# Choosing of tokens by rows of expert and eighth of a sequence: fused compare and count, clamped candidates, lists through 32-row matmuls

### What does this kernel compute?

```python
def expert_choice(xn, w_router, w_gate, w_up, w_down):
    ...
    cap = EC_CAPACITY_FACTOR * t // N_EXPERTS
    aff = jax.nn.softmax((xt @ w_router).astype(jnp.float32), axis=-1)
    g, idx = lax.top_k(aff.T, cap)
    xe = xt[idx]
    hdn = jax.nn.silu(jnp.einsum('ecd,edf->ecf', xe, w_gate)) * jnp.einsum('ecd,edf->ecf', xe, w_up)
    ye = jnp.einsum('ecf,efd->ecd', hdn, w_down)
    ye = ye * g[..., None].astype(ye.dtype)
    y = jnp.zeros_like(xt).at[idx.reshape(-1)].add(ye.reshape(-1, shp[-1]))
    return y.reshape(shp)

def encoder(x, mem, ...):
    ...
        x = x + o @ w_out[l]
        x = x + expert_choice(rmsnorm(x, g_ffn[l]), w_router[l], w_gate[l], w_up[l], w_down[l])
    return rmsnorm(x, g_final)
```

### What was edited?

`choose_phase` is rewritten; its removed lines are those of the listing above and are left out here. The affinities are turned so that a row (partition) holds one expert's values in one eighth of a sequence, 256 values in two groups for the long sequence and 128 in one for the short one. The 30 bits of a value are split into two numbers of 15 bits. A round of the threshold search is now: per sequence, one VectorE instruction that compares and counts along the row, one matmul with one column that sums the eight rows of an expert (and scales the difference from the wanted number by 2^32), and one VectorE instruction that clamps this sum between the two next candidates; one more makes those two candidates for both sequences. The rounds are 30 as before, 15 for each half, and written out with no loop. Positions come from prefix scans along the rows. A slot is read out as a count: for each expert, matmuls over its group of 32 rows bring the running counts of the row that holds the slot, and VectorE or ScalarE count how many are below the slot's number. No list goes through DRAM; the constants come as one input of 128 x 631 (`pick`) beside `ident`.

```diff
...
+    CE = P // NE
+    ROUNDS = BITS // 2
+    TOP = float(1 << 15)
+    tiles = (slice(0, 2), slice(2, 3))
...
+        def col(name, n=None):
+
+            at, width = PICK[name]
+            return pick[:, at:at + width] if n is None else pick[:, at + n:at + n + 1]
...
+            @block.gpsimd
+            def _(pool):
+                pool.wait_ge(s["masked"], 1)
+                nc.gpsimd.tensor_copy(low[:], low_i[:]).then_inc(s["low_set"], 1)
+
+            @block.scalar
+            def _(act):
+                act.wait_ge(s["loaded"], 32)
+                nc.scalar.activation(same[:], col("same"), ACT.Copy).then_inc(s["consts_set"], 1)
+                nc.scalar.activation(below[:], col("below"), ACT.Copy).then_inc(s["consts_set"], 1)
+                nc.scalar.activation(bases[:].rearrange("p g e -> p (g e)"), col("bases"), ACT.Copy).then_inc(s["consts_set"], 1)
+                act.wait_ge(s["run_set"], 2)
+                for j in range(4):
+                    nc.scalar.activation(runs_of[:, j, :], run[:].rearrange("p g c -> p (g c)"), ACT.Copy, scale=col("lane", j))\
+                        .then_inc(s["lanes_set"], 1)
+                for e in range(NE):
+                    act.wait_ge(s["expert_ps"], e + 1)
+                    ge(act, s["signed"], e - 1)
+                    nc.scalar.activation(sign[:, e % 2, :], ps_a[:, e % RE, 0:P], ACT.Sign, bias=col("middle"), scale=-1.0,
+                                         accum_out=signs[:, e:e + 1]).then_inc(s["signed"], 1)
...
+                bits = ps_x[:, 0:3 * P].bitcast(I32)
+                dve.wait_ge(s["turned"], 1)
+                nc.vector.tensor_scalar(high_i[:].rearrange("p g c -> p (g c)"), bits, ROUNDS, None, ALU.arith_shift_right)\
+                    .then_inc(s["shifted"], 1)
+                nc.vector.tensor_scalar(low_i[:].rearrange("p g c -> p (g c)"), bits, (1 << ROUNDS) - 1, None, ALU.bitwise_and)\
+                    .then_inc(s["masked"], 1)
+                dve.wait_ge(s["shifted"], 1)
+                nc.vector.tensor_scalar(high[:], high_i[:], TOP, None, ALU.mult).then_inc(s["high_set"], 1)
+                dve.wait_ge(s["loaded"], 32)
+                dve.wait_ge(s["cand_set"], 1)
+                nc.vector.tensor_tensor(ends[:], cand[:].rearrange("p (q one) -> p q one", one=1).broadcast_to([P, 2, 2]),
+                                        col("steps")[:, 0:2].rearrange("p (one b) -> p one b", one=1).broadcast_to([P, 2, 2]),
+                                        ALU.add).then_inc(paired[0], 1)
+
+                def mark(data, seq, r):
+                    ge(dve, moved[seq], r)
+                    ge(dve, summed[seq], r)
+                    n = tiles[seq]
+                    nc.vector.tensor_scalar(junk[seq][:, 0:n.stop - n.start, :], data[:, n, :], cand[:, seq:seq + 1],
+                                            col("start", seq), ALU.is_ge, ALU.add, accum_out=hits[:, seq:seq + 1])\
+                        .then_inc(hit[seq], 1)
+
+                def move(seq, r):
+                    dve.wait_ge(summed[seq], r + 1)
+                    dve.wait_ge(paired[0], r + 1)
+                    nc.vector.scalar_tensor_tensor(out=cand[:, seq:seq + 1], in0=ps_n[seq][:, 0:1], scalar=ends[:, seq, 0:1],
+                                                   in1=ends[:, seq, 1:2], op0=ALU.min, op1=ALU.max).then_inc(moved[seq], 1)
+
+                def pair(r):
+                    for seq in range(2):
+                        dve.wait_ge(moved[seq], r)
+                    nc.vector.tensor_tensor(ends[:], cand[:].rearrange("p (q one) -> p q one", one=1).broadcast_to([P, 2, 2]),
+                                            col("steps")[:, 2 * r:2 * r + 2].rearrange("p (one b) -> p one b", one=1)
+                                            .broadcast_to([P, 2, 2]), ALU.add).then_inc(paired[0], 1)
+
+                dve.wait_ge(s["high_set"], 1)
+                mark(high, 0, 0)
+                mark(high, 1, 0)
+                for r in range(ROUNDS):
+                    for seq in range(2):
+                        move(seq, r)
+                        if r + 1 < ROUNDS:
+                            mark(high, seq, r + 1)
+                    if r + 1 < ROUNDS:
+                        pair(r + 1)
...
+                nc.vector.tensor_scalar(found[:, 0, :], cand[:], -TOP / 2, None, ALU.add).then_inc(s["found_set"], 1)
+                dve.wait_ge(s["found_set"], 1)
+                for seq in range(2):
+                    nc.vector.tensor_scalar(near[:, tiles[seq], :], high[:, tiles[seq], :], found[:, 0, seq:seq + 1], -TOP,
+                                            ALU.subtract, ALU.max).then_inc(s["clipped"], 1)
+                nc.vector.memset(cand[:], TOP / 2).then_inc(s["cand_set"], 1)
+                dve.wait_ge(s["low_set"], 1)
+                dve.wait_ge(s["clipped"], 2)
+                dve.wait_ge(s["cand_set"], 2)
+                for seq in range(2):
+                    nc.vector.scalar_tensor_tensor(out=near[:, tiles[seq], :], in0=near[:, tiles[seq], :], scalar=TOP,
+                                                   in1=low[:, tiles[seq], :], op0=ALU.min, op1=ALU.add).then_inc(s["near_set"], 1)
...
+                for which, op, done in ((0, ALU.is_gt, s["split_gt"]), (1, ALU.is_equal, s["split_eq"])):
+                    for seq in range(2):
+                        nc.vector.tensor_scalar((gt, eq)[which][:, tiles[seq], :], near[:, tiles[seq], :], found[:, 1, seq:seq + 1],
+                                                0.0, op, ALU.add, accum_out=sizes[:, which, seq:seq + 1]).then_inc(done, 1)
+                dve.wait_ge(s["sizes_ps"], 1)
+                nc.vector.scalar_tensor_tensor(out=need[:], in0=ps_n[0][:, 0:2], scalar=-2.0 ** -32, in1=col("caps"),
+                                               op0=ALU.mult, op1=ALU.add).then_inc(s["need_set"], 1)
...
+                for seq in range(2):
+                    n = (tiles[seq].stop - tiles[seq].start) * P
+                    at = lambda x: x[:, tiles[seq], :].rearrange("p g c -> p (g c)")
+                    nc.vector.tensor_tensor_scan(at(e_run), at(eq), need[:, seq:seq + 1].broadcast_to([P, n]), offs[:, 1, seq:seq + 1],
+                                                 ALU.add, ALU.min).then_inc(s["e_set"], 1)
+                    nc.vector.tensor_tensor_scan(at(g_run), at(gt), at(gt), offs[:, 0, seq:seq + 1], ALU.add, ALU.max)\
...
+                    nc.vector.tensor_tensor(run[:, tiles[seq], :], e_run[:, tiles[seq], :], g_run[:, tiles[seq], :], ALU.add)\
+                        .then_inc(s["run_set"], 1)
...
+                for g, (x0, x1, n) in enumerate(((begin[:, 0:1], run[:, 0, P - 1:P], 2 * P), (run[:, 0, P - 1:P], run[:, 1, P - 1:P], 2 * P),
+                                                 (begin[:, 1:2], run[:, 2, P - 1:P], P))):
+                    nc.vector.tensor_scalar(after[:, g, 0:n], col("slots")[:, 0:n], x0, None, ALU.is_ge).then_inc(s["after_set"], 1)
+                    dve.wait_ge(s["after_set"], g + 1)
+                    nc.vector.scalar_tensor_tensor(out=holds[:, g, 0:n], in0=col("slots")[:, 0:n], scalar=x1, in1=after[:, g, 0:n],
+                                                   op0=ALU.is_lt, op1=ALU.mult).then_inc(s["holds_set"], 1)
+                for e in range(NE):
+                    dve.wait_ge(s["expert_ps"], e + 1)
+                    ge(dve, s["counted"], 2 * (e - 1) + 2)
+                    for j in range(2):
+                        nc.vector.tensor_scalar(less[:, j, :], ps_e[:, e % RE, j, :], col("slot", j), 0.0, ALU.is_le, ALU.add,
+                                                accum_out=count[:, j, e:e + 1]).then_inc(s["counted"], 1)
+                dve.wait_ge(s["bases_ps"], 1)
+                dve.wait_ge(s["counted"], 2 * NE)
+                base = ps_b[:, 0:3 * NE].rearrange("p (j e) -> p j e", e=NE)
+                nc.vector.tensor_tensor(slots[:, 0:2, :], count[:], base[:, 0:2, :], ALU.add).then_inc(s["slots_set"], 1)
...
             @block.tensor
             def _(pe):
+                pe.wait_ge(s["loaded"], 32)
+                pe.wait_ge(s["arranged"], 2)
+                for g in range(3):
+                    x_ = nc.tensor.transpose(ps_x[:, g * P:(g + 1) * P], turn[:, g, :, :].rearrange("p e c -> p (e c)"), ident[:])
+                x_.then_inc(s["turned"], 1)
+                pe.wait_ge(s["consts_set"], 3)
+                for r in range(2 * ROUNDS):
                     for seq in range(2):
+                        pe.wait_ge(hit[seq], r + 1)
+                        ge(pe, moved[seq], r)
+                        nc.tensor.matmul(ps_n[seq][:, 0:1], same[:], hits[:, seq:seq + 1], start=True, stop=True).then_inc(summed[seq], 1)
+                pe.wait_ge(s["split_gt"], 2)
+                pe.wait_ge(s["split_eq"], 2)
+                for seq in range(2):
+                    pe.wait_ge(moved[seq], 2 * ROUNDS)
```

(152 more changed lines are left out.)

128 lines of the change are left out of this document (2 added, 126 removed).

### What does the profiler show before the change?

One profiled execution on the slowest core, in us unless ns is written; L12 is line 12 of the kernel. 1 busy time (PEld: TensorE's weight loads), 2 busy tenths in 40 slices (PEclk: granted clock), 3 DMA queues, 4 the chain that ended last, 5 costly groups with the idle time before them and its releaser, 6 DMA issues. The chain is left out here.

```text
span 3671.1 us, 58503 instructions
## 1 busy us (share of the span) xinstructions
PE 3377.0 (92%) x22261; PEld 3095.1 (84%) x22261; DVE 1684.9 (46%) x3608; ACT 1375.3 (37%) x2881; POOL 508.4 (14%) x477
## 2 busy tenths in 40 slices
PE   5999999997899996999629999999999999999996
PEld 2888888886788885888519999999999999999996
DVE  3554444553566665555363333333333333333454
ACT  4333333333567764333103333333333333333443
POOL 0111111112211111222000111100111110011122
PEclk8999999998899998999659999999999999999998
DMA  5111111116443334554115554444454453445675
GB/s 192 46 49 49 54 54 51 48 45 196 151 102 101 115 99 136 180 179 174 55 40 177 151 159 150 150 127 149 150 161 149 151 150 121 155 150 156 208 253 193
DMA packets 338091, 474.85 MB, mean 129 GB/s; under 512 B 23776, under 2 KB 251744, under 8 KB 337760
## 3 DMA queue, kind: packets, MB, share of 16 engines
q1 hardware_dynamic: 319312, 403.93, 34.3%
q0 software_dynamic: 18576, 68.03, 6.7%
HBM read 360.21 MB, written 111.67 MB: 129 GB/s over the span
## 5 line engine op out<-in xcount | busy, mean ns | idle before, releaser
L1863 DVE TENSOR_TENSOR exp_w_lo<-exp_stage,exp_w_hi 128x2048 fp32r<-128x2048 f32 x192 | 440.1, 2292 | 674.4 <-ACT exp_w_hi L1797 669.7
L1797 ACT ACTIVATE exp_w_hi<-exp_stage 128x2048 fp32r<-128x2048 f32 x192 | 366.6, 1909 | 139.9 <-DMA exp_stage<-in_w_gate 133.9
L1970 PE MATMUL exp_ps_g<-exp_xT_hi,exp_w_lo 128*128 128x384 f32 x1024 | 351.0, 343 | 22.3 <-issue 20.5
L1970 PE MATMUL exp_ps_g<-exp_xT_hi,exp_w_hi 128*128 128x384 f32 x1024 | 350.3, 342 | 0.0
L1970 PE MATMUL exp_ps_g<-exp_xT_lo,exp_w_hi 128*128 128x384 f32 x1024 | 350.3, 342 | 0.0
L1970 PE MATMUL exp_ps_u<-exp_xT_hi,exp_w_hi 128*128 128x384 f32 x1024 | 346.0, 338 | 0.0
L1970 PE MATMUL exp_ps_u<-exp_xT_lo,exp_w_hi 128*128 128x384 f32 x1024 | 345.9, 338 | 0.0
L1970 PE MATMUL exp_ps_u<-exp_xT_hi,exp_w_lo 128*128 128x384 f32 x1024 | 345.8, 338 | 0.0
L922 ACT ACTIVATE att_prob<-att_prob,att_o 128x256 f32<-128x256 f32 (+1 forms) x576 | 265.0, 461 | 177.5 <-DVE att_o L955 177.5
L896 PEld LDWEIGHTS att_ps_o<-att_v,att_probT 128*128 128x128 f32 x1920 | 228.9, 194 | 51.7 <-ACT att_probT L930 45.1
L1741 POOL DMA_INDIRECT scratch_y<-exp_ye,route_slots x45 | 97.0, 2155 | 1227.8 <-ACT exp_ye L1835 1218.3
(11 more groups left out here) (286 smaller groups left out, 7733.7 us busy)
## 6 DMA issues: line engine op xcount, KB each, us to landing
exp_stage<-in_w_gate SPq DMA_DIRECT2D x128, 512.0 KB, 4.4
exp_stage<-in_w_up SPq DMA_DIRECT2D x128, 512.0 KB, 4.5
exp_stage<-in_w_down SPq DMA_DIRECT2D x128, 512.0 KB, 4.5
mix_o<-scratch_o SPq DMA_DIRECT2D x72, 264.0 KB, 3.0
att_v<-scratch_v SPq DMA_DIRECT2D x64, 256.0 KB, 4.0
scratch_xn<-mix_xn SPq DMA_DIRECT2D x24, 520.0 KB, 3.1
prj_x<-in_x SPq DMA_DIRECT2D x24, 512.0 KB, 3.3
att_v<-scratch_v SPq DMA_DIRECT2D x192, 64.0 KB, 2.1
```

Of the source, the lines that this page charges most:

```text
L1797: nc.scalar.activation(w_hi[:, m % RW, :, :], stage[:, m % RS, :, :], ACT.Copy).then_inc(s["w_hi_sb"], 1)
L1863: nc.vector.tensor_tensor(w_lo[:, m % RW, :, :], stage[:, m % RS, :, :], w_hi[:, m % RW, :, :].bitcast(F32), ALU.subtract).then_inc(s["w_l ...
L1970: x_ = nc.tensor.matmul(ps[:, f, 0:S], a[:, m % RW, k, f * P:(f + 1) * P], b[:, k, :], start=(n == 0), stop=(n == 3 * KC - 1))
```

### How long did it take before?

| | |
|---|---|
| median of 3 runs | 3671.95 us (3671.79 to 3673.77) |
| the profiled execution: its time, its span | 3672.87 us, 3671.1 us |
| granted TensorE clock, mean of the span | 0.957 |
| PE busy | 3377.0 us (92%) |
| DVE busy | 1684.9 us (46%) |
| ACT busy | 1375.3 us (37%) |
| granted clock from 1780 us to 1920 us | 0.50 |
| PE, DVE, ACT busy from 1780 us to 1880 us | 33.84, 54.72, 1.75 us |

### What was predicted before the run?

The prediction took latency, not work, to bound the choosing stage, wholly on the path. Start 6.5, rounds 40.5, halves 2, positions 8, lists 12 and end 1 us sum to 70 us, 52.5 us less: 3619 us, range 3606 to 3636 us.

### Faster or slower?

Run time went down by 1.2%.

The kernel after the change takes 3629.01 us (median of 4 runs, 3621.21 to 3630.97), the kernel before 3672.86 us beside it (4 runs, 3671.79 to 3674.25). The ratio is 0.9879, with a 95% interval of 0.9867 to 0.9891: faster by 1.2%, 43.9 us. On a second chip the same kernel took 3623.71 us against 3669.82 us, ratio 0.9873 (0.9857 to 0.989).

What follows compares the result with a forecast made beforehand.

Steps and rivals of the forecast that it cites:

- all of the stage is on the path: Choosing stage, alone between two barriers: all its 122.5 us count, with the mixing before and experts behind unchanged.
- latency, not work, bounds the stage: Choosing stage of the kernel before, 122.5 us: its time was said to be set by latency rather than work.
- the gain is a sum over parts in series: Choosing stage: start, rounds, splits with scans and holding rows, and lists add up to 70 us, 52.5 us less than before.
- the matmul and the hop to it hide behind the other sequence's compare: Each threshold-search round: the summing matmul and the hop to it add no time, hidden behind the other sequence's compare.
- a round takes 1.35 us: Threshold search: 1.35 us a round with the waits, 40.5 us for 30, against 2.02 us for the one shown before.
- the change of halves: Threshold search, switching between the two 15-bit halves: 2 us on top of the 40.5 us for 30 rounds.
- start 6.1 us for 6.5: Start of the stage: the same 4 us as before and about 2.5 us of turning and splitting, 6.5 us.
- positions 7.6 for 8: Splits, scans and holding rows after the rounds: about 8 us, from some twenty operations of 0.2 to 0.6 us.
- lists 13.5 for 13: Reading out 16 experts at about 0.75 us each, 12 us, and 1 us to end; that pace was among the least sure.
- the 0.63 us that the plain pair took before: Each round: the two compares, now with a fused count no row priced, keep about 0.63 us of the pair before.
- the three small operations: Each round on VectorE: three small operations at about 0.2 us replace three others.
- The rival, a kernel of 3685 us: Rounds: 60 fused compares and counts each 1.1 us over the assumption add 66 us, giving 3685 us; slower given 0.02.

### Why was the prediction right, and what it mis-sized?

**What made the kernel faster.** The stage that chooses the tokens fell from 122.5 us to 75.4 us in the traces, 47.2 us, of which 43.9 us show in the medians. It stands alone between two barriers, with TensorE at a granted clock of 0.50 in both kernels. The lists gave 25.2 us (38.64 to 13.47 us), the 30 rounds 16.3 us (64.56 to 48.27 us, of which about 4.1 us are a loop that was written out, by its trace; no run took out the loop alone), ties and positions 7.8 us (15.34 to 7.57 us); the start took 2.1 us more. Before, the lists cost three one-hot operations on VectorE for each of 24 tiles, at 1.27 us a tile, and then 8 us of copies and a trip through DRAM; now each of 16 experts costs 0.75 us and nothing leaves the chip's own memories.

**That all of the stage is on the path: right.** With the lists read out three times instead of once, the stage grew by 24.3 us and the kernel by 24.0 us on the same chip (3647.67 us against 3623.71 us). Set against the kernel before on the same chip, every variant says the same but one:

| kernel | its stage shorter by | its median shorter by |
|---|---|---|
| new | 47.2 us | 43.9 us |
| new, second chip | 47.5 us | 46.1 us |
| ten matmuls for each sum | 46.4 us | 45.2 us |
| compare and count apart | 34.2 us | 33.2 us |
| rounds of before put back | 28.6 us | 30.7 us |
| lists read out three times | 23.2 us | 22.2 us |
| lists read out twice | 35.3 us | 43.8 us |

The last one is off by 8.5 us. Its trace is shorter before and behind the stage, where its code is that of the new kernel, and why is open.

**That latency, not work, bounds the stage: true of the rounds before, not of the rest.** In the rounds before VectorE was busy 56% of the time (36.12 of 64.56 us). In the ranks it was busy 85% (12.98 of 15.34 us) and in the lists 86% (33.36 of 38.64 us), and these two parts gave 33 of the 47.2 us: there VectorE was rid of work (46.34 us before, 17.34 us after). The sum did not use the statement. In the new rounds VectorE is busy 88% of the time, so they too are bound by its own instructions, and that is why the price of the fused form counts in full.

**That the gain is a sum over parts in series: right.** With the rounds of before and their loop put back into the new kernel, the rounds took 64.5 us again, the stage 93.9 us, and the kernel 3639.15 us, still 0.9913 of the kernel before. So positions and lists carry their part by themselves.

**That the matmul and the hop to it hide behind the other sequence's compare: right.** With ten matmuls for each sum, TensorE's part of a sum went from 0.19 us to 0.43 us and a round stayed at 1.56 us; the kernel took 3624.59 us.

**That a round takes 1.35 us: wrong, it takes 1.56 us.** This is the term that was mis-sized. The rounds and the change of halves were put at 42.5 us and took 48.3 us, 5.8 us more; the other parts came out within 0.5 us each (start 6.1 us for 6.5, positions 7.6 for 8, lists 13.5 for 13). The reading out took the 0.75 us an expert that it was put at, of which the prediction had been unsure. In the positions two of the four prefix scans took 0.73 and 0.75 us, above the 0.2 to 0.6 us allowed for an operation; others made up for it. The stage was put at 70 us and took 75.4 us. The prediction let the two compares, now with a count, keep the 0.63 us that the plain pair took before. They take up VectorE for 0.79 us a round, from 0.46 us for 256 columns and 0.33 us for 128. The durations tell why. Without a count the compare takes 352 ns for 256 columns and 285 ns for 128, 0.52 ns a column. With it, it takes 539 and 404 ns, 1.05 ns a column, so it runs at half the pace. A second instruction of 85 ns, the read of the accumulator, comes with each. The remaining 0.05 us a round is in the three small operations: each held the next up for about 0.26 us (clamp to compare, ends to clamp), where 0.2 us and a share of the waits had been allowed.

The Trainium skill, in "SBUF — State Buffer", section "Who interferes with whom", names `tensor_scalar` among the instructions that can enter the modes which use both read ports, "not the form that also writes out its accumulator". The two slopes above, 0.52 ns a column without the count and 1.05 ns with it, agree. The Trainium skill says in "VectorE: DVE Perf Modes", section "Two Vector instructions with no wait between them", that an operation that writes out its accumulator is two instructions; the trace shows the second as a row of its own, of 85 ns.

**Was the fused form still right to take?** Yes. With compare and count as two instructions, the rounds took 61.3 us instead of 48.3 us and the kernel 3636.61 us. Half pace in one instruction beats full pace and then a reduce of 422 ns. Of the 16.3 us that the rounds gained, 13.1 us go once the fusion is undone. The 3.2 us that are left are no faster rounds: such a round takes 2.00 us, and a round of before took 2.02 us where it was written out. They are the loop of before, which made its 30 rounds about 4.1 us longer than 30 written-out ones and is gone, less 1.3 us for the change of halves; the rounds themselves give 0.4 us. So the rows of expert and eighth, the one matmul for 16 or 8 and the clamp made a round shorter only together with the fused count.

**The rival, a kernel of 3685 us, did not come.** It asked that a fused compare and count take 1.1 us more than assumed; it takes 0.08 us more of VectorE for each of 60.

**The forecast of 3619 us against 3629.01 us.** Of the 10 us, 5.4 us are the stage, and 0.9 us lie in the kernel before, which took 3672.86 us beside the new one and 3671.95 us in the runs that the forecast started from. In the profiled execution the stage also began 2.6 us later than before, in code that did not change, and on a second chip the same kernel began it within 0.5 us of that time and took 3623.71 us. So some us of the rest are spread between executions and say nothing of the change.

### What carries over to other kernels?

In a search of many short rounds, count what each instruction keeps its engine busy, start to start, for two interleaved chains; once they hide each other's hops, only that sum matters: here nine more matmuls in the shadow of each compare left a round at 1.56 us. A compare that also counts paid twice per column and a read of the accumulator here, and was still better than compare and reduce apart. Time some rounds inside a loop and some outside it before giving their gain to the new instructions: a quarter of the gain of these rounds was the loop. Look for the work that is repeated per tile with full width before tuning the rounds: the lists, not the search, held the largest gain.

### What did the runs show of the hardware that was not expected?

- In the loop of the kernel before, a round of the same VectorE instructions took 2.11 to 2.47 us, against 2.01 to 2.02 us written out.
- On VectorE, a compare of f32 against a value of each row, written as bf16, took 352 ns for 256 columns and 285 ns for 128; with a count along the row, 539 ns and 404 ns, and 85 ns for the read of the accumulator. From the start of the counting form of 256 columns to the start of the next instruction were 0.46 us (the read begins there, and so does the next).
- A group of ten matmuls of one column, same weights named each time, took 0.43 us at the granted clock of 0.50, against 0.19 us for one: 0.03 us for each further one.
- A prefix scan on VectorE took 751 ns for 256 columns and 477 ns for 128, 2.1 ns a column, the most of the VectorE instructions of the new stage.
- Two builds with the same code outside a stage lay up to 7 us apart before it and 5 us behind it in single traces, in a kernel of 3.6 ms.
